# Broadcasts later on TensorE, doubled vectors behind the values, last gathers in halves

**Profiler page.** The page is one execution under the profiler, slowest core; times in us unless marked ns, Lnnn a source line. Parts: engine busy times, 40 slices in busy tenths (PEclk is TensorE's granted clock), DMA queues, the critical chain, the costliest instruction groups (busy, mean ns, idle before and its releaser), DMA issues.

```text
span 347.6 us, 5423 instructions; the slowest of 8 cores (341.4 to 347.6 us)
## 1 busy us (share of the span) xinstructions
PE 217.6 (63%) x2174; PEld 134.2 (39%) x2174; DVE 180.7 (52%) x451; ACT 107.5 (31%) x292; POOL 81.7 (24%) x75
## 2 busy tenths in 40 slices
PE   3999976999999997974433842456323333333323
PEld 3999333987768785561100610044000000100001
DVE  2589965632440634449743369454885333443341
ACT  3666436222020321242612121622125122431223
POOL 0000000101000005517553252452425333440000
PEclk9999999899998888885555585557555555555555
DMA  6999999999999506999999999999999999999980
GB/s 185 274 334 312 329 324 344 317 330 324 314 329 326 181 0 165 305 334 339 332 338 327 332 326 336 343 327 328 327 339 334 331 329 341 334 338 333 328 294 17
DMA packets 21026, 104.25 MB, mean 300 GB/s; under 512 B 2472, under 2 KB 3624, under 8 KB 12936
## 3 DMA queue, kind: packets, MB, share of 16 engines
q0 software_dynamic: 9360, 67.11, 57.8%
q1 hardware_dynamic: 11496, 36.77, 33.0%
q10 hardware_dynamic: 144, 0.01, 0.0%
HBM read 103.63 MB, written 0.26 MB: 299 GB/s over the span
## 4 chain that ended last, share of the span: by engine, by line
DMA 42%; PE 41%; DVE 6%; ACT 5%; issue 2%; POOL 1%; SPq 0%; POOLq 0%; DVEq 0%
DMA rows<-in_w_experts,eidx 29%; DMA rows<-in_w_experts,half_idx 8%; PE ps L1209 8%; PE ps L1020 7%; PE ps L1267 6%; PE ps L1045 4%; DMA wb<-in_w_blocks 4%; DVE rows L954 3%; PE ps L1224 3%; PE ps L1246 2%; PE ps L1197 2%; PE ps L1323 2%; PE ps L1308 1%; PE ps L1103 1%; POOL rows L398 1%
## 5 line engine op out<-in xcount | busy, mean ns | idle before, releaser
L1323 PE MATMUL ps<-rows,diag 128*32 128x256 f32 x512 | 63.7, 602 | 106.6 <-ACT diag L606 106.4
L954 DVE SCALAR_TENSOR_TENSOR rows<-rows,hgd 128x1024 f32<-128x1024 f32 x64 | 78.0, 1225 | 85.1 <-DMA rows<-in_w_experts,eidx 84.4
L398 POOL DMA_INDIRECT rows<-in_w_experts,eidx x63 | 76.5, 1214 | 149.1 <-PE ps L1323 91.0
L1323 PEld LDWEIGHTS ps<-rows,diag 128*32 128x32 f32 x512 | 13.3, 136 | 154.1 <-ACT diag L606 152.4
L601 ACT ACTIVATE acts<-dots,stat 128x1 f32<-128x1 f32 x64 | 18.8, 294 | 120.7 <-DVE rows L954 120.7
L1209 PE MATMUL ps<-pt,xr 128*128 128x256 f32 x96 | 26.2, 416 | 0.0
L1267 PE MATMUL ps<-wb,hg_t 128*32 128x128 f32 x512 | 21.3, 342 | 0.0
L606 ACT ACTIVATE diag<-gmask,acts 128x32 f32<-128x32 f32 x64 | 20.6, 322 | 2.1
L1267 PEld LDWEIGHTS ps<-wb,hg_t 128*32 128x32 f32 x512 | 19.4, 141 | 2.8 <-issue 2.1
L1209 PEld LDWEIGHTS ps<-pt,xr 128*128 128x128 f32 x96 | 18.9, 211 | 2.6
L375 POOL TENSOR_TENSOR decay<-decay,r_bc 128x288 f32<-128x288 f32 (+1 forms) x2 | 2.1, 1072 | 60.8 <-DMA decay<-in_decay 50.7
(11 more groups left out here) (231 smaller groups left out, 376.8 us busy)
## 6 DMA issues: line engine op xcount, KB each, us to landing
wb<-in_w_blocks SPq DMA_DIRECT2D x52, 512.0 KB, 17.6
chunk_raw<-in_key_chunks SPq DMA_DIRECT2D x8, 400.0 KB, 8.7
xr<-in_x_rows SPq DMA_DIRECT2D x4, 512.0 KB, 14.4
xb_raw<-in_x_second SPq DMA_DIRECT2D x2, 512.0 KB, 14.7
rows<-in_w_experts,eidx POOLq DMA_INDIRECT x63, 26.8
rope<-in_rope SPq DMA_DIRECT2D x1, 544.0 KB, 16.0
decay<-in_decay SPq DMA_DIRECT2D x1, 416.0 KB, 12.3
wg<-in_w_gates SPq DMA_DIRECT2D x1, 256.0 KB, 12.1
```

The costliest lines, as they stand in the source:

```text
L398: nc.gpsimd.indirect_dma_start(out=rows[j][:, :, :].rearrange("p a d -> p (a d)"), out_offset=None, in_=w_experts, in_offset=bass.Indirect ...
L954: nc.vector.scalar_tensor_tensor(rows[j][:, 0, :], rows[j][:, 0, :], 1.0, hgd[w][:, :], ALU.mult, ALU.mult, accum_out=dots[:, u, k:k + 1]) ...
L1323: ins = nc.tensor.matmul(ps[tile32(a), w, 0:QUARTER], diag[:, n % DRING, :], rows[place_of(n)][:, 1, a * QUARTER:(a + 1) * QUARTER], start ...
```

**Starting point.**

| what | before |
|---|---|
| time, median of 3 runs | 350.4 us (350.26 to 350.87) |
| time of the profiled execution | 349.35 us |
| its span (slowest core) | 347.6 us |
| spans of the eight cores | 341.4 to 347.6 us |
| TensorE (matmul) busy | 217.6 us, 63% |
| VectorE busy | 180.7 us, 52% |
| ScalarE busy | 107.5 us, 31% |
| GpSimd busy | 81.7 us, 24% |
| DMA queues together | 104.25 MB, mean 300 GB/s |

**Computes.**

```python
def reference(...):
    h = jnp.concatenate([meta, x], axis=1)                  # 16 + 512 tokens of 1024
    h = h + mixer_sublayer(h, ...)                          # mLSTM heads and retention heads
    h = h + peer_ffn(rmsnorm(h, norm2_w[l]), ...)
    return rmsnorm(h, final_norm_w)[:, N_META:]

# mixer_sublayer: 4 mLSTM heads (decay from gates, stabilised by a running maximum)
log_f = jax.nn.log_sigmoid(f_pre)
b = jnp.cumsum(log_f, axis=-1)
...
d_log = b[..., :, None] - b[..., None, :] + log_i[..., None, :]
m_t = jnp.maximum(inter_log, jnp.max(d_log, axis=-1))
s = jnp.einsum('bhncd,bhnjd->bhncj', q, k) * jnp.exp(d_log - m_t[..., None])
...
# and 4 retention heads
s = jnp.einsum('bhncd,bhnjd->bhncj', q, k) * decay_intra[None, :, None]

def peer_ffn(x, w_query, sub_keys, w_down, w_up):           # 8 heads, 16 experts of 16,384 each
    q = (xb @ w_query).astype(F32).reshape(TB, PEER_HEADS, 2, PEER_QDIM // 2)
    s = jnp.einsum('thpd,pnd->thpn', q, sub_keys.astype(F32))
    ...
    top, sel = lax.top_k(cand, PEER_TOPK)
    gate = jax.nn.softmax(top, axis=-1)
    u = jnp.take(w_down, eidx, axis=0)
    act = jax.nn.gelu(jnp.einsum('thkd,td->thk', u, xb).astype(F32), approximate=False)
    vv = jnp.take(w_up, eidx, axis=0)
    return jnp.einsum('thk,thkd->td', (gate * act).astype(xb.dtype), vv)
```

**Patch.**

- The roots of the last two row tiles (`turn_r(1)`) are broadcast behind the second wave's scores on the first tokens, into bank 7 in place of bank 5, and no longer ahead of the first wave's token scores.
- The second wave's broadcasts for its maxima come after the turned probabilities of the first wave, right before the own gates' matmuls. ScalarE and VectorE do the first wave's weights ahead of the second's gates.
- `own_twice(0)` goes from between the second wave's token weightings to behind its values, into banks 4 and 5.
- The last two gathers each come in two halves, both first halves before both second halves.
- ScalarE and VectorE wait for the small first load one instruction later, the rope table shares a semaphore, and the second tokens' input lies in two contiguous parts.

```diff
@@ -285,7 +286,10 @@
         QP_BANK = [0, 6]
         QPT_BANK = [4, 6]
         PX_BANK = [(6, 7, 4, 5), (6, 7, 0, 1)]
-        PT_BANK, SMALL_BANK, PT_COUNT = [3, 0], [2, 6], [0, 2]
+        PT_BANK, PT_COUNT = [3, 0], [0, 2]
+        SMALL_AT = [(2, NB), (6, 0)]
+        R_AT = [(0, 0), (7, NB)]
+        DUP_BANK = [4, 6]
         V_BANK = [2, 6]
         RS_OUT = [ps[:, 0, 0:NA], wrapped(0)]
         S_OUT = [ps[:, 3, 0:NA], wrapped(4)]
...
@@ -394,13 +398,15 @@
                 if last is not None:
                     pool.wait_ge(added, last + 1)
                 j = place_of(n)
-                if n < GATHERS - 1:
+                if n < GATHERS - 2:
                     nc.gpsimd.indirect_dma_start(out=rows[j][:, :, :].rearrange("p a d -> p (a d)"), out_offset=None, in_=w_experts,
                                                  in_offset=bass.IndirectOffsetOnAxis(ap=eidx[:, u, k:k + 1], axis=0)).then_inc(gathered[j], 16)
                 else:
-                    for h, done in ((0, gathered[j]), (1, last_half)):
-                        nc.gpsimd.indirect_dma_start(out=rows[j][:, h, :], out_offset=None, in_=w_experts.rearrange("e (h d) -> (e h) d", h=2),
-                                                     in_offset=bass.IndirectOffsetOnAxis(ap=half_idx[:, h:h + 1], axis=0)).then_inc(done, 16)
+                    nc.gpsimd.indirect_dma_start(out=rows[j][:, 0, :], out_offset=None, in_=w_experts.rearrange("e (h d) -> (e h) d", h=2),
+                                                 in_offset=bass.IndirectOffsetOnAxis(ap=half_idx[:, 0, n - GATHERS + 2:n - GATHERS + 3], axis=0)).then_inc(gathered[j], 16)
+            for n in (GATHERS - 2, GATHERS - 1):
+                nc.gpsimd.indirect_dma_start(out=rows[place_of(n)][:, 1, :], out_offset=None, in_=w_experts.rearrange("e (h d) -> (e h) d", h=2),
+                                             in_offset=bass.IndirectOffsetOnAxis(ap=half_idx[:, 1, n - GATHERS + 2:n - GATHERS + 3], axis=0)).then_inc(out_half[n - GATHERS + 2], 16)
 
 
         @block.scalar
...
@@ -419,6 +425,8 @@
             def chunk(k):
                 act.wait_ge(chunk_loaded[CHUNK_SEM[k]], CHUNK_COUNT[k])
                 nc.scalar.copy(wk_h[:, k, :], wk_raw[:, k, :]).then_inc(wk_hi, 1)
+                if k == 0:
+                    act.wait_ge(first_loaded, 16)
                 nc.scalar.mul(xa_h[:, k, :], xa_raw[:, k, :], g_row(k)).then_inc(xa_hi, 1)
 
             def second(k):
...
@@ -473,7 +480,7 @@
 
             def keep_r(c):
                 act.wait_ge(r_mm, c + 1)
-                src = ps[:, 0, 0:NA] if c == 0 else ps[:, 5, 0:NB]
+                src = ps[:, 0, 0:NA] if c == 0 else ps[:, 7, NB:2 * NB]
                 cols = slice(0, NA) if c == 0 else slice(NA, TOK)
                 nc.scalar.copy(r_bc[:, cols], src).then_inc(r_read, 1)
                 act.wait_ge(r_read, c + 1)
...
@@ -529,9 +536,9 @@
             high_qpt(1)
             act.wait_ge(xs_lo, 1)
             row_roots(1)
+            weights(0)
             keep_r(1)
             forget_logs(1)
-            weights(0)
             weights(1)
 
             def turned_probs(w, i):
...
@@ -586,7 +593,7 @@
             def own_twice(w):
                 for half in range(2):
                     act.wait_ge(dup_done, 2 * w + half + 1)
-                    nc.scalar.copy(hgd[w][:, half * 512:(half + 1) * 512], ps[:, 6 + half, :]).then_inc(dup_ready, 1)
+                    nc.scalar.copy(hgd[w][:, half * 512:(half + 1) * 512], ps[:, DUP_BANK[w] + half, :]).then_inc(dup_ready, 1)
 
             def exp_gates(u):
                 act.wait_ge(dist_ready, u + 1)
...
@@ -623,11 +630,11 @@
             gain_tokens(1, 0, pa_act)
             gain_tokens(1, 1, pa_act)
             own_norm(0)
-            own_twice(0)
             gain_tokens(1, 2, pa_act)
             gain_tokens(1, 3, pa_act)
             exp_gates(0)
             head_roots(1)
+            own_twice(0)
             keep_own(1)
             own_norm(1)
             own_twice(1)
...
@@ -801,9 +809,9 @@
             highest(0)
             decayed(0)
             low_qpt(1)
+            weighted(0)
             scale_gates(1)
             sum_gates(1)
-            weighted(0)
             decayed(1)
             highest(1)
             weighted(1)
...
@@ -929,7 +937,7 @@
                 link(nc.vector.tensor_reduce(sel[:, half, :], pick[:, half, :, :].rearrange("p (k s) a -> p k (s a)", s=2), AX.X, ALU.add))
                 if (u, half) == (UNITS - 1, 1):
                     for h in range(2):
-                        nc.vector.tensor_scalar(half_idx[:, h:h + 1], sel[:, half, TOP8 - 1:TOP8], 2.0, float(h), ALU.mult, ALU.add)
+                        nc.vector.tensor_scalar(half_idx[:, h, :], sel[:, half, TOP8 - 2:TOP8], 2.0, float(h), ALU.mult, ALU.add)
                 nc.vector.tensor_copy(eidx[:, u, ks], sel[:, half, :]).then_inc(routed, 1)
 
             def gate_mask(u):
...
@@ -1053,11 +1061,14 @@
             def turn_r(c):
 
                 pe.wait_ge(rstd_ready, c + 1)
-                pe.wait_ge(*((qpt_lo, 2) if c else (k_turned, 1)))
-                at = 0
+                if c:
+                    pe.wait_ge(qpt_lo, 4)
+                else:
+                    pe.wait_ge(k_turned, 1)
+                bank, at = R_AT[c]
                 for t in ((0, 1, 2), (3, 4))[c]:
                     r = SMALL if t == 0 else P
-                    ins = nc.tensor.matmul(ps[:, 5 * c, at:at + r], rstd[0:r, t:t + 1].broadcast_to([r, P]), ident[0:r, 0:r], start=True, stop=True)
+                    ins = nc.tensor.matmul(ps[:, bank, at:at + r], rstd[0:r, t:t + 1].broadcast_to([r, P]), ident[0:r, 0:r], start=True, stop=True)
                     at += r
                 ins.then_inc(r_mm, 1)
 
...
@@ -1155,20 +1166,31 @@
             pe.wait_ge(qt_ready, 2)
             turned_scores(0)
             turn_projected(1)
-            turn_r(1)
             token_scores(0, 0)
             pe.wait_ge(pr_ready, 1)
             pe.wait_ge(m_ready, 1)
             turned_scores(1)
             token_scores(1, 0)
-            pe.wait_ge(g_up, 2)
-            nc.tensor.matmul(ps[:, 6, WRAP:512], ind, gu[U_ROWS, SEG1], start=True, stop=True)
-            nc.tensor.matmul(ps[:, 7, 0:NB], ind, gu[U_ROWS, SEG2], start=True, stop=True)
-            pe.wait_ge(wt_ready, 1)
-            nc.tensor.matmul(B_OUT[1], ind, gb[U_ROWS, NA:TOK], start=True, stop=True).then_inc(u_done, 1)
-            pe.wait_ge(r_read, 2)
+            turn_r(1)
             token_scores(1, 1)
 
+            def own_gates(ks):
+                for k in ks:
+                    wk = block_of(B_O + k)
+                    for w in range(WAVES):
+                        for h in range(HEADS):
+                            ins = nc.tensor.matmul(ps[tile32(h), w, 0:2 * P], xo[:, k, w * Q:(w + 1) * Q], wk[:, h * 2 * P:(h + 1) * 2 * P],
+                                                   start=k == 0, stop=k == KD - 1)
+                        if k == KD - 1:
+                            ins.then_inc(o_done, 1)
+
+            def second_maxima():
+                pe.wait_ge(g_up, 2)
+                pe.wait_ge(r_read, 2)
+                nc.tensor.matmul(ps[:, 6, WRAP:512], ind, gu[U_ROWS, SEG1], start=True, stop=True)
+                nc.tensor.matmul(ps[:, 7, 0:NB], ind, gu[U_ROWS, SEG2], start=True, stop=True)
+                pe.wait_ge(wt_ready, 1)
+                nc.tensor.matmul(B_OUT[1], ind, gb[U_ROWS, NA:TOK], start=True, stop=True).then_inc(u_done, 1)
 
             def turn_probs(w, i):
                 for t in (2 * i + 1, 2 * i + 2):
...
@@ -1179,25 +1201,18 @@
 
             def turn_small(w):
 
+                bank, at = SMALL_AT[w]
                 for g, part in enumerate((pm[w], pr[w])):
                     for n in range(3):
-                        ins = nc.tensor.matmul(ps[tile32(n), SMALL_BANK[w], g * P:(g + 1) * P], part[:, 0:SMALL], ident, start=True, stop=True)
+                        ins = nc.tensor.matmul(ps[tile32(n), bank, at + g * P:at + (g + 1) * P], part[:, 0:SMALL], ident, start=True, stop=True)
                 ins.then_inc(pt_done, 1)
 
             pe.wait_ge(pm_ready, 1)
             turn_probs(0, 0)
-            pe.wait_ge(m_ready, 2)
             turn_small(0)
-
+            second_maxima()
             pe.wait_ge(pr_ready, 2)
-            for k in range(KD):
-                wk = block_of(B_O + k)
-                for w in range(WAVES):
-                    for h in range(HEADS):
-                        ins = nc.tensor.matmul(ps[tile32(h), w, 0:2 * P], xo[:, k, w * Q:(w + 1) * Q], wk[:, h * 2 * P:(h + 1) * 2 * P],
-                                               start=k == 0, stop=k == KD - 1)
-                    if k == KD - 1:
-                        ins.then_inc(o_done, 1)
+            own_gates(range(KD))
 
 
             def weighted_tokens(w, k, first=0, last=None):
...
@@ -1301,11 +1316,9 @@
             def own_twice(w):
```

(44 more changed lines are left out.)

**After the run.** The kernel now needs 1.5% less time.

The kernel became faster. In the first comparison the changed kernel took 347.53 us (median of 12 runs, 342.13 to 349.83) and the kernel before 350.24 us; the ratio is 0.985, with an interval of 0.981 to 0.989. A second comparison, with both kernels on another chip, gave 342.91 us against 345.76 us: 0.990, interval 0.988 to 0.993, or 3.4 us less (345.76 x 0.0097). The profiled execution of the changed kernel took 345.84 us.

What follows compares the result with a forecast made beforehand. Bound by waits mostly through TensorE up to the first gather, then by full DMA engines; broadcasts 1.0, doubling 2.1, copies -0.2 and end 0.5 sum to 3.4 us, giving 347.0 us, range 345.0 to 349.3.

Steps and rivals of the forecast that it cites:

- the doubling of the own vectors: TensorE, ahead of the last token weightings: moved behind the values, where TensorE waits anyway, it brings first gathers 2.1 us.
- Its price: Turned outputs before the first gathers: 0.2 us taken back for the copies they now wait for.
- The broadcasts: TensorE before the gathers: broadcasting the last rows' roots later, behind token scores, gains 1.0 us net.
- the removed wait: TensorE before the first gather: 3.4 us standing for the last rows' roots, replaced by about 2.4 us of new wait.
- The end: Last gathers: both first halves land before the second ones, dot products finish earlier, last bytes end the run; 0.5 us, estimated.
- The start: Beginning of the kernel: brings nothing, as later weight loads wait on a full DMA.
- The way to slower: Later gate sums delay output weights' loads until the DMA queue drains, halved gathers cost bandwidth: 352 us; slower 0.06.
- The sum: Whole kernel: 1.0 + 2.1 - 0.2 + 0.5 = 3.4 us, giving 347.0 us.

**Why the prediction was right, and where not.**

**The main cause.** The last two thirds of the kernel are 64 gathers of 1 MB at a full DMA, so the end follows the first gather on the slowest core: from the first gather to the last scaling of the output it took 208.5 to 209.0 us, as a mean over the cores, in all six kernels that were traced on two other chips. Taking the doubling of the own vectors out of TensorE's way to that gather is what made the kernel faster: from the end of the own gates to the first gather it saved 1.7 us on cores at full granted clock (43.17 to 41.44) and 2.1 us on cores at 0.81 (47.4 to 45.4), which end last. With that move and the halved gathers but the broadcasts where they were, the kernel took 343.21 us against 346.02 of the kernel before on that chip; with the broadcasts moved and the doubling where it was, 345.78; with neither, 345.62. The nine runs of the two variants with the doubling moved (340.57 to 343.96 us) all lie under the fifteen of the two without (344.78 to 346.23 us); of the kernel before, 2 of 13 runs on that chip lie under 344 us too. The forecast was 2.1 us, the length of the doubling's matmuls; it held on the cores at 0.81 and was 0.4 us high on those at 1.00. Its price, the turned outputs that wait for ScalarE's copies, was put at 0.2 us and is about 0.35 where two cores can be compared: the seventh gather, which waits for the output projection, stands 9.9 us behind the first and not 9.6 us (core 6, full clock in the trace of before and in that of the changed kernel), but at 135.2 us and not at 137.1.

**The broadcasts: net size right, contents not.** The roots' broadcast and the one for the second wave's maxima went later on TensorE. The prediction set the removed wait of 3.4 us against a new one of 2.4 us, 1.0 us net, and left the clock at plus or minus 1 us. The new wait was 2.5 us. The mean of the four traces in the new order (32 core samples) against the three in the old one (24) is: own gates begin 2.3 us earlier (16.6 against 18.9 us behind the turned queries) and take 1.5 us longer (8.7 against 7.3 us), 0.8 us net. The clock acted on both sides. Behind the old wait the token scores ran low and took 4.71 us; without it they take 3.2. Behind the new wait the own gates run low: the granted clock was 0.50 from 71 to 77 us on the slowest core of the changed kernel on the second chip, which is 1.2 GHz, while on two cores whose clock stayed at 1.00, which is 2.4 GHz, they took 7.11 us. The Trainium skill ("TensorE: Matmul & The Clock Gate", "What's actually happening") says that an idle TensorE is gated down to half its clock and released by activity; the traces agree with it on most cores, as the clock fell to 0.50 at the old wait on 23 of 24 and at the new one on 30 of 32, while it stayed at 1.00 through the same wait on the rest. In the device time this part can't be told from nothing: 345.78 us with the broadcasts moved and the doubling where it was, 345.62 us with neither moved.

**The end: the step that failed.** The prediction gave 0.5 us to the two halved gathers, because the dot product, the gelu, the diagonal and the table load leave the chain. They do leave it, and from the last expert byte to the last scaling of the output it takes 3.2 us and not 3.9. But no gain is left over the whole stretch that can be told from the scatter: from the first gather to the last scaling it took 208.7 to 208.9 us with four halves and 209.0 us with two, on the same chip, and 211.7 against 211.9 us on the first. The prediction took the landing of the last byte as fixed. It came 0.5 to 0.7 us later behind the first gather in the kernels with four halves. GpSimd has one more transfer to issue: from the issue of the 63rd of the 64 gathers to the very last issue it took 4.1 us before (308.29 to 312.41) and 5.5 us after (304.13 to 309.60). That this issue, and not the smaller pieces in the DMA, moves the landing is likely from these numbers, but no run isolates it.

**The start.** The prediction expected nothing from the later waits for the first load and the new input layout, and with these and the halves alone the ratio was 1.000 (0.997 to 1.004). In the first comparison's traces the turned queries ended at 56.7 us on average and not at 57.3, which is within the scatter of the cores.

**The way to slower** that it named, the output weights' loads held back by the later gate sums until the DMA queue drains, did not happen. The queue of weight loads waited 7.8 us for the gate sums and not 6.1, but the DMA engines never ran dry on it: in stretches of 4 us their share stayed between 0.96 and 1.03 from 56 to 112 us.

**The sum** was 3.4 us. In the second comparison (342.91 against 345.76 us), which has the tighter interval, it was 3.4 us (2.6 to 4.1). That it meets the forecast so closely is partly luck: the parts that the traces show, 0.8 us for the broadcasts, 1.7 to 2.1 us for the doubling and nothing clear for the end, add up to 2.5 to 2.9 us. The first comparison gave 5.1 us (3.8 to 6.5), while at the same granted clock the first gather moved by 3.2 us (clock 1.00) and 3.7 us (clock 0.81) in its traces. A part of the rest may be the clock: in the changed kernel's lowest run, 342.13 us, no core had a mean granted clock under 0.739, while four cores of its profiled run, 345.84 us, had 0.709 to 0.712. The cores' clocks in the other runs of the kernel before are not on record there, so this stays open.

**What to carry to other kernels.**

Where a long stretch of transfers ends the kernel, look for the semaphore that releases its first transfer, and take everything out of the engine's order ahead of it that is not needed until later; it is worth its own duration, even where the work only moves. A wait moved on TensorE took its low clock along on nearly every core, so price the instructions behind the new place at the low clock too, and don't fill a wait with dummy matmuls without timing the whole kernel (here it took 343.74 us with the wait filled and 342.91 without). Splitting the last transfers shortened the tail behind the last byte by 0.7 us here, but the last byte came about as much later.

**What the runs showed of the hardware.**

The granted clock of 0.81 is a state of its own beside 0.50 and 1.00. From 104 to 120 us in the changed kernel's first trace cores 2 to 5 had 0.81 and cores 0, 1, 6 and 7 had 1.00; in the trace of before it was cores 0 and 1 alone; on the chip of the second comparison it was all eight, in the changed kernel and in the one with its wait filled. It cost 3.9 us on the way to the first gather (45.4 against 41.5 us in that first trace), more than the 3.4 us that the whole change brought on the second chip. The Trainium skill ("TensorE: Matmul & The Clock Gate", "Seeing it yourself") names a peak-current limiter of 13/16 of the clock, which is 0.81, when three cores of a die run dense matmuls, and says that it takes the whole die. The value agrees with the rows; the extent differs in that first trace, where cores 2 and 3 stood at 0.81 beside cores 0 and 1 at 1.00, and cores 4 and 5 beside 6 and 7.

That limit came on at about 76 us in place of 100 us when 2.5 us of idle time were filled with matmuls, on all eight cores of that run. The stretch from the own gates to the first gather took 48.4 us there and not 45.4. Whether the fill's data, its place or only the missing pause brings the limit on was not tried.
